# Making the state-space tables inside the convolution stage of a hybrid decoder layer

## The diff under test

The preparation moves from the state-space stage into the convolution stage. Its eleven loads are issued by SyncE at the start of that stage. ScalarE makes its part of the parameters between the diagonals of the taps and the first eviction; VectorE makes parameters and two sets of W tables ahead of the first norm, the other two after the merges of blocks 0 and 1. TensorE makes the transposes and maps in 24 units of four, two after each of the later channel tiles of blocks 1 to 4, in three more PSUM banks. Buffers that idle at the time hold the temporaries. Fourteen experts instead of 15 are cast in memory, 14 halves issued in each of the two stages; one more expert is cast as it is loaded. GpSimd makes the first two angle steps of the state-space stage before it issues its casts, and clears the carry maps after that.

```diff
-NCOPY = 15
+NCOPY = 14
 def copied(j):
-    return j >= 3 and j % 3 == 1
+    return 3 <= j < 3 * NCOPY + 3 and j % 3 == 1
+UNITS_GC = 6
+CONV_HALVES = 14
+def prep_sp(sp, d, c, t):
+    for tile, name in ((t.ldt, "ldt2"), (t.are, "are2"), (t.aim, "aim2"), (t.didx, "c_didx")):
+        sp.dma_start(out=tile[:], in_=d.I[name]).then_inc(t.prm_ld, 16)
+    for tile, name in ((t.bx1, "bx1"), (t.bx2, "bx2"), (t.cs0, "ct1"), (t.ct2, "ct2")):
+        sp.dma_start(out=tile[:], in_=d.I[name]).then_inc(t.mat_ld, 16)
+    for tile, name in ((t.par, "c_par"), (t.blk, "c_blk"), (t.swp, "c_swp")):
+        sp.dma_start(out=tile[:], in_=d.I[name]).then_inc(t.mask_ld, 16)
+def prep_params_act(act, c, t):
+    act.wait_ge(t.prm_ld, 64)
+    act.activation(t.dt, t.ldt, AF.Exp).then_inc(t.dt_ready, 1)
...
+def prep_unit_pe(pe, c, t, n):
+    gc, u = n // UNITS_GC, n % UNITS_GC
+    W, Wq = t.W[gc % 2], t.Wq[gc % 2]
+    if n == 0:
+        pe.wait_ge(t.cs_ready, 1)
+    pe.wait_ge(t.W_ready, 2 * gc + 2)
...
+    bank = t.pb[n % 3]
+    for x in range(4):
+        dd = 4 * (u % 2) + x
+        to = bank[:, x * 128:(x + 1) * 128]
+        if u < 4:
+            ins = pe.transpose(to, (W if u < 2 else Wq)[:, dd].rearrange("p g i -> p (g i)"), c.ident[:])
+        else:
...
+    ins.then_inc(t.unit_ready, 1)
 def conv_pool(pool, d, c, t):
-    cast_halves(pool, d, c, 0, 13)
+    cast_halves(pool, d, c, 0, CONV_HALVES)
 def conv_act(act, d, c, t):
...
+    prep_params_act(act, c, t)
     for bi in range(5):
         conv_evac_act(act, c, t, bi, 0)
         if bi >= 1:
             conv_mean_act(act, c, t, bi - 1)
         conv_evac_act(act, c, t, bi, 1)
         if bi >= 1:
+            prep_take_act(act, t, bi - 1)
             conv_silu_act(act, c, t, bi - 1)
 def conv_dve(dve, d, c, t):
...
+    ssm_params_dve(dve, c, t)
+    ssm_weights_dve(dve, c, t, 0)
+    ssm_weights_dve(dve, c, t, 1)
     for bi in range(5):
         conv_norm_dve(dve, c, t, bi)
+        if bi < 4:
+            prep_take_dve(dve, t, bi)
         conv_merge_dve(dve, c, t, bi)
+        if bi < 2:
+            ssm_weights_dve(dve, c, t, bi + 2)
 def conv_pe(pe, d, c, t):
         for m in range(1, 4):
             conv_taps_pe(pe, c, t, bi, m)
+            if bi >= 1:
+                prep_unit_pe(pe, c, t, UNITS_GC * (bi - 1) + 2 * (m - 1))
+                prep_unit_pe(pe, c, t, UNITS_GC * (bi - 1) + 2 * (m - 1) + 1)
 def ssm_pool(pool, d, c, t):
+    pool.wait_ge(t.cidx_ld, 16)
+    ssm_angles_pool(pool, c, t, 0)
+    pool.memset(t.Hst[:, :, 0:1], 0.0).then_inc(t.h_zero, 1)
+    ssm_angles_pool(pool, c, t, 1)
     pool.dma_start(out=t.wgl[:], in_=d.I["w_glu"].rearrange("p (k n) -> p k n", k=4)).then_inc(t.wgl_ld, 16)
+    cast_halves(pool, d, c, CONV_HALVES, 2 * NCOPY)
     pool.memset(t.CC[:], 0.0).then_inc(own.sem, own.up())
...
-    cast_halves(pool, d, c, 13, 2 * NCOPY)
...
 def ssm_pe(pe, d, c, t):
-    pe.wait_ge(t.cs_ready, 1)
-    for gc in range(4):
-        ssm_prep_pe(pe, c, t, gc)
-    pe.wait_ge(t.wp_taken, 8)
-    pe.wait_ge(t.wq_taken, 8)
     ssm_states_pe(pe, c, t, 0)
...
             # the convolution stage
+            prep_sp(sp, d, c, t)
             sp.wait_ge(c.cc_st, 32)
             conv_pool(pool, d, c, t)
```

More of the change, by code:

```diff
@@ new lines, in prep_params_act @@
+def prep_params_act(act, c, t):
+    act.wait_ge(t.prm_ld, 64)
+    act.activation(t.dt, t.ldt, AF.Exp).then_inc(t.dt_ready, 1)
+    act.wait_ge(t.xd_ready, 1)
+    act.activation(t.magd[:], t.xd, AF.Exp).then_inc(t.mag_ready, 1)
+    act.wait_ge(t.fd_ready, 1)
+    act.activation(t.sn, t.fd[:], AF.Sin, scale=TURN).then_inc(t.trig_ready, 1)
+    act.wait_ge(t.mag_ready, 1)
+    act.activation(t.fabs, t.fd[:], AF.Abs).then_inc(t.abs_ready, 1)
+    act.wait_ge(t.abs_ready, 1)
+    act.activation(t.cs, t.fabs, AF.Sin, scale=-TURN, bias=c.halfpi[:, :]).then_inc(t.trig_ready, 1)
@@ new lines, in prep_unit_pe @@
+def prep_unit_pe(pe, c, t, n):
[4 more added lines that the diff above has]
+    pe.wait_ge(t.W_ready, 2 * gc + 2)
+    if n >= 3:
+        g, v = (n - 3) // UNITS_GC, (n - 3) % UNITS_GC
+        if v < 2:
+            pe.wait_ge(t.wp_taken, 4 * g + 2 * v + 2)
+        elif v < 4:
+            pe.wait_ge(t.wq_taken, 4 * g + 2 * (v - 2) + 2)
+        else:
+            pe.wait_ge(t.T_taken, 2 * g + v - 4 + 1)
+    bank = t.pb[n % 3]
[4 more added lines that the diff above has]
+            ins = pe.transpose(to, (W if u < 2 else Wq)[:, dd].rearrange("p g i -> p (g i)"), c.ident[:])
+        else:
+            cs = t.cs0[:, gc * 8:(gc + 1) * 8, :].rearrange("p g i -> p (g i)")
+            ins = pe.matmul(to, W[:, dd].rearrange("p g i -> p (g i)"), cs, start=True, stop=(dd > 0))
+            if dd == 0:
+                ins = pe.matmul(to, c.ident[:], t.dgD[:, gc, :], start=False, stop=True)
+    ins.then_inc(t.unit_ready, 1)
@@ new lines, in prep_take_act, with prep_take_dve @@
+def prep_take_act(act, t, gc):
+    if gc == 0:
+        act.wait_ge(t.mask_ld, 48)
+    for u in range(2):
+        n = UNITS_GC * gc + u
+        act.wait_ge(t.unit_ready, n + 1)
+        for r in range(2):
+            act.activation(t.WP[:, gc, r, 4 * u:4 * u + 4, :], t.pb[n % 3][:].rearrange("p (d s) -> p d s", d=4), AF.Copy, scale=t.par[:, r:r + 1]).then_inc(t.wp_taken, 1)
+def prep_take_dve(dve, t, gc):
+    for u in range(2, 6):
+        n = UNITS_GC * gc + u
+        ds = slice(4 * (u % 2), 4 * (u % 2) + 4)
+        bank = t.pb[n % 3][:].rearrange("p (d s) -> p d s", d=4)
+        dve.wait_ge(t.unit_ready, n + 1)
+        if u < 4:
+            for r in range(2):
+                dve.tensor_scalar(t.WQ[:, gc, r, ds, :], bank, t.par[:, r:r + 1], None, ALU.mult).then_inc(t.wq_taken, 1)
+        else:
+            dve.tensor_tensor(t.T[:, gc, ds, :], bank, t.blk[:].unsqueeze(1).to_broadcast([128, 4, 128]), ALU.mult).then_inc(t.T_taken, 1)
@@ new lines, in ssm_params_dve @@
+def ssm_params_dve(dve, c, t):
+    own = t.dve_own
+    B3 = [128, L, G]
+    didx = t.didx[:].unsqueeze(2).to_broadcast(B3)
+    dve.wait_ge(t.prm_ld, 64)
+    dve.tensor_scalar(t.sgn2pi[:], c.sgn[:], TURN, None, ALU.mult)
+    dve.tensor_scalar(t.are, t.are, -1e-4, None, ALU.min).then_inc(own.sem, own.up())
+    dve.wait_ge(t.dt_ready, 1)
+    dve.wait_ge(own.sem, own.n)
+    dve.tensor_tensor(t.th[:], t.aim, t.dt, ALU.mult).then_inc(own.sem, own.up())
+    dve.tensor_tensor(t.t1[:], t.are, t.dt, ALU.mult).then_inc(own.sem, own.up())
+    dve.wait_ge(own.sem, own.n)
+    dve.tensor_tensor(t.xd, t.t1[:].unsqueeze(1).to_broadcast(B3), didx, ALU.mult).then_inc(t.xd_ready, 1)
+    dve.tensor_scalar(t.ki[:], t.th[:], 1.0 / TWO_PI, None, ALU.mult).then_inc(own.sem, own.up())
+    dve.wait_ge(own.sem, own.n)
+    dve.scalar_tensor_tensor(t.th[:], t.ki[:], -CW1, t.th[:], ALU.mult, ALU.add).then_inc(own.sem, own.up())
+    dve.wait_ge(own.sem, own.n)
+    dve.scalar_tensor_tensor(t.th[:], t.ki[:], -CW2, t.th[:], ALU.mult, ALU.add).then_inc(own.sem, own.up())
+    dve.wait_ge(own.sem, own.n)
+    dve.tensor_scalar(t.th[:], t.th[:], 1.0 / TWO_PI, None, ALU.mult).then_inc(own.sem, own.up())
+    dve.wait_ge(own.sem, own.n)
+    dve.tensor_tensor(t.fd[:], t.th[:].unsqueeze(1).to_broadcast(B3), didx, ALU.mult).then_inc(own.sem, own.up())
+    dve.wait_ge(own.sem, own.n)
+    dve.tensor_copy(t.kd, t.fd[:]).then_inc(own.sem, own.up())
+    dve.wait_ge(own.sem, own.n)
+    dve.tensor_tensor(t.fd[:], t.fd[:], t.kd, ALU.subtract).then_inc(t.fd_ready, 1)
+    dve.wait_ge(t.mat_ld, 64)
+    dve.tensor_scalar(t.cs0[:], t.cs0[:], c.sgn[:, 0:1], None, ALU.mult).then_inc(t.cs_ready, 1)
+    dve.tensor_tensor(t.den[:], t.are, t.are, ALU.mult).then_inc(own.sem, own.up())
+    dve.tensor_tensor(t.t1[:], t.aim, t.aim, ALU.mult).then_inc(own.sem, own.up())
+    dve.wait_ge(own.sem, own.n)
+    dve.tensor_tensor(t.den[:], t.den[:], t.t1[:], ALU.add).then_inc(own.sem, own.up())
+    dve.wait_ge(own.sem, own.n)
+    dve.reciprocal(t.den[:], t.den[:]).then_inc(own.sem, own.up())
+    for m in range(4):
+        dve.tensor_scalar(t.dgD[:, m, :], c.ident[:], c.vec4[:, V_D, m:m + 1], None, ALU.mult)
+    dve.wait_ge(t.mask_ld, 48)
+    dve.tensor_copy(t.swpb[:], t.swp[:])
+    dve.wait_ge(t.mag_ready, 1)
+    dve.wait_ge(t.trig_ready, 2)
+    dve.tensor_tensor(t.arr[:], t.magd[:], t.cs, ALU.mult).then_inc(own.sem, own.up())
+    dve.tensor_tensor(t.ai[:], t.magd[:], t.sn, ALU.mult).then_inc(own.sem, own.up())
+    dve.wait_ge(own.sem, own.n)
+    dve.tensor_scalar(t.ais[:], t.ai[:], c.sgn[:, 0:1], -1.0, ALU.mult, ALU.mult).then_inc(t.pow_ready, 1)
+    dve.tensor_scalar(t.t1[:], t.arr[:, 0, :], -1.0, None, ALU.add).then_inc(own.sem, own.up())
+    dve.wait_ge(own.sem, own.n)
+    dve.tensor_tensor(t.cfr[:], t.t1[:], t.are, ALU.mult).then_inc(own.sem, own.up())
+    dve.tensor_tensor(t.t2[:], t.ai[:, 0, :], t.aim, ALU.mult).then_inc(own.sem, own.up())
+    dve.tensor_tensor(t.cfi[:], t.ai[:, 0, :], t.are, ALU.mult).then_inc(own.sem, own.up())
```

(168 more changed lines are left out.)

9 lines of the change are left out of this document (4 added, 5 removed).

## The program it belongs to

```python
def layer(x, ...):
    n = rms_norm(x, g_norm_mix) * (1.0 + sc1) + sh1
    proj = n @ w_in
    ys, hr, hi = ssm_mixer(proj[..., :SSM_WIDTH], ...)
    yc, new_buf = conv_mixer(proj[..., SSM_WIDTH:], ...)   # 31 taps, layer norm, silu
    merged = jnp.concatenate([rms_norm(ys, g_out_ssm), rms_norm(yc, g_out_conv)], axis=-1) @ w_out
    x = x + gt1 * merged
    n2 = rms_norm(x, g_norm_ffn) * (1.0 + sc2) + sh2
    x = x + gt2 * hier_moe(n2, ...)                        # hid = silu(h @ w1[e]) * (h @ w3[e]); out += c * (hid @ w2[e])

def ssm_mixer(u, h0_re, h0_im, a_re, a_im, log_dt, b_re, b_im, c_re, c_im, d_skip, w_glu, b_glu):
    lam_re, lam_im, dt = jnp.minimum(a_re, -1e-4), a_im, jnp.exp(log_dt)[:, None]
    mag = jnp.exp(lam_re * dt)
    ab_re, ab_im = mag * jnp.cos(lam_im * dt), mag * jnp.sin(lam_im * dt)
    ...                                                    # coef = (A_bar - 1) / Lambda, bb = coef * b
    _, _, hr, hi = lax.associative_scan(_complex_affine_combine, (a_seq_re, a_seq_im, bu_re, bu_im), axis=1)
    ...                                                    # y = Re(C h) + D u, gelu, GLU
```

## Baseline

| what | value |
| --- | --- |
| time, median of 3 (lowest to highest) | 1696.98 us (1696.08 to 1701.25) |
| profiled execution, its span | 1695.67 us, 1694.1 us |
| TensorE busy in the span | 1239.0 us (73%) |
| VectorE, ScalarE, GpSimd busy | 784.4, 558.2, 447.6 us |
| 250 to 290 us (convolution) | TensorE busy 40.00 of 40, VectorE 18.52, ScalarE 14.70, DMA share 0.97 |
| 395 to 470 us (state-space, its beginning) | TensorE busy 18.67 of 75, VectorE 59.45, GpSimd 49.63, DMA share 0.65 |
| 500 to 550 us (state-space, its steps) | TensorE busy 18.24 of 50, VectorE 45.09, GpSimd 47.50, DMA share 1.02 |

### Profiler output for the unedited kernel

How to read it: one execution, slowest core, us unless ns; L and a number is a source line. 1 busy time by engine, 2 the same in 40 slices (tenths; PEclk the granted TensorE clock), 3 DMA queues, 4 the chain that set the end, 5 groups by cost and what they waited for, 6 DMA issues and landing times. The chain is left out here.

```text
span 1694.1 us, 23465 instructions; the slowest of 8 cores (1657.0 to 1694.1 us)
## 1 busy us (share of the span) xinstructions
PE 1239.0 (73%) x8386; PEld 766.9 (45%) x8386; DVE 784.4 (46%) x1058; ACT 558.2 (33%) x823; POOL 447.6 (26%) x390
## 2 busy tenths in 40 slices
...
GB/s 175 201 125 90 82 111 104 109 112 82 88 112 111 110 109 113 118 230 248 186 78 31 172 203 195 187 198 202 233 203 190 176 183 203 211 223 45 208 335 239
DMA packets 63002, 268.14 MB, mean 158 GB/s; under 512 B 27083, under 2 KB 27851, under 8 KB 49191
## 3 DMA queue, kind: packets, MB, share of 16 engines
...
## 5 line engine op out<-in xcount | busy, mean ns | idle before, releaser
L1597 PE MATMUL p_gup<-s_xT,s_wsl 128*128 128x256 bf16 x3072 | 349.3, 275 | 2.5 <-DVE s_xT L1568 2.5
L1597 PEld LDWEIGHTS p_gup<-s_xT,s_wsl 128*128 128x128 bf16 x3072 | 304.0, 99 | 53.3 <-issue 7.8
L1617 PE MATMUL p_dnp<-s_wsl,s_hid 128*128 128x512 bf16 x768 | 199.8, 400 | 56.9 <-ACT s_yo L1524 56.2
L1548 DVE TENSOR_TENSOR s_hid<-p_gup,s_sgs 128x512 bf16<-128x512 f32 x96 | 65.1, 690 | 206.1 <-ACT s_sgs L1511 204.1
L1426 POOL DMA_INDIRECT ys_scr<-s_yo,s_yrow_i x96 | 112.9, 1177 | 123.4 <-DVE s_yo L1561 102.4
L1617 PEld LDWEIGHTS p_dnp<-s_wsl,s_hid 128*128 128x128 bf16 x768 | 69.7, 100 | 162.6 <-issue 110.0
L1235 POOL DMA_INDIRECT s_w_out_b<-n_scr,s_xrow_i x96 | 100.9, 1051 | 79.2 <-PE p_tpx L1577 48.8
L561 PE MATMUL p_cps<-s_gluB,s_diag 128*128 128x512 bf16 x496 | 111.1, 385 | 12.4 <-DVE s_diag L539 12.4
L1511 ACT ACTIVATE s_sgs<-p_gup 128x512 f32<-128x512 f32 x96 | 55.7, 595 | 192.8 <-PE p_gup L1597 192.8
L1506 ACT CAST s_wsl<-s_wf 128x2560 bf16<-128x2560 f32 x32 | 74.4, 2326 | 133.7 <-DMA s_wf<-w,s_wrow_i 127.5
L1542 DVE CAST s_wsl<-s_wf 128x3584 bf16<-128x3584 f32 x32 | 64.7, 2022 | 111.8 <-DMA s_wf<-w,s_wrow_i 111.8
...
## 6 DMA issues: line engine op xcount, KB each, us to landing
...
```

The source lines that it names most:

```text
L1548: dve.tensor_tensor(t.hid[j % 2][:, 2 * q:2 * q + 2, :], t.gup[:, 2 * q:2 * q + 2, 256:512], t.sgs[:, 2 * q:2 * q + 2, :], ALU.mult).then_ ...
L1597: ins = pe.matmul(t.gup[:, n, x * 256:(x + 1) * 256], w[:, x * 4096 + k * DE + n * 128:x * 4096 + k * DE + (n + 1) * 128], t.xT[j % 2][:, ...
L1617: ins = pe.matmul(t.dnp[h][:], t.hid[j % 2][:, k, s * 128:(s + 1) * 128], w[:, W13 + k * D + h * 512:W13 + k * D + (h + 1) * 512], start=( ...
```

## Expected

TensorE was taken to pace the convolution stage, VectorE's preparation and then GpSimd's angles the state-space stage. The terms summed as 1697 + 186 + 8 - 38 + 2 = 1855 us; predicted 1852, range 1828 to 1874.

## Measured

The kernel now needs 7.7% more time.

The changed kernel takes 1831.23 us (median; 1821.36 to 1841.72), the kernel before beside it 1699.12 us: a ratio of 1.0767, 95% interval 1.0688 to 1.0846. It is slower by some 130 us. Runs in which one die shows a lower granted clock than the other and a longer time are left out of the times and ratios.

The account below looks back on a forecast made before the run.

Parts of the forecast that it names:

- the rival that the loads would be through in 10 us: Convolution stage: small loads win the engines before casts fill them, landing in some 10 us; time 1680 us; chance of faster 0.07.
- The delay in the convolution stage: Convolution stage: block 0 normalised at 430 instead of 244.65, 186 us late; inserted transposes add about 8 us.
- A step of this delay: Convolution stage: four parameter loads, 576 packets at 4.2 a microsecond, take some 135 us; ScalarE's first eviction waits for them.
- The mis-sized step: State-space stage: GpSimd's angle-step waits of 12.64 and 23.40 us go, plus a little at the start; about 38 us saved.
- a little at the start: State-space stage, its start: a small saving beyond the 36 us of GpSimd's waits, making about 38 us together.
- the change that was summed, +158: Whole kernel: 186 us late, 8 for transposes, 38 saved, 2 for the expert cast; 1697 becomes 1855 us.
- One expert less cast ahead: Expert stage: one expert more is cast while the experts run, costing some 2 us.
- The strongest way to the other side: Convolution stage: small loads land in some 10 us, preparation costs about 20 on busy TensorE; 1680 us; chance of faster 0.07.

## Afterwards

### Why the prediction was right

The forecast was 1852 us, between 1828 and 1874, slower; measured were 1831.23 us. The direction and the mechanism held. One term was mis-sized, and in another two errors cancelled.

- **The main cause.** Eleven small loads, issued together with fourteen casts of half an expert, took turns with the casts' 33 KB packets on the DMA engines: a load of 4 KB took 74.1 us to land, the last matrix 203.8, the last mask 205.0. ScalarE, VectorE and TensorE wait for them in program order, and the convolution stage grew from 192.1 to 385.5 us. When the casts were made to wait for the loads, and nothing else was changed, all loads landed within 10 us, the stage took 212.3 us and the kernel 1651.34 us, some 2% faster than the one before (1683.5 beside it). When the casts' packets were cut to 12 KB, the stage took 301.8 us and the kernel 1746.2.
- **Where this could be read beforehand.** In the state-space stage of the kernel before, a small store under the casts moved 84 packets in the 20 us in which the casts moved 84 of their own, 0.01 MB against 2.23 MB. Equal packets, not equal bytes: that spoke against the rival that the loads would be through in 10 us. The same trace has the price too: this store, of 16 KB, took 40.6 us from issue to landing, and the next one behind it 75.6. The Trainium skill, "DMA: Bandwidth & Descriptors", section "Queues, rings and completion order", states that each DMA engine goes round its queues and switches after a whole packet, typically of 9 to 17 descriptors. On the turns the trace agrees, with these counts and with 160 against 159 packets when the packets were smaller; but the packets that it counts hold one row of a load each (144 for a load of 128 rows, 16 of them more than its rows).
- **The delay in the convolution stage** was summed to 194 us (186 for VectorE's first layer norm, 8 for the inserted transposes that no wait hides); measured were +193.4. That it fits so well is luck, for two errors of some 5 us cancelled. Counted from the start of the stage, the first layer norm came 190.8 us later, and the stage behind it was 2.6 us longer, not 8. The casts ended near 412 us, not 408: 9.96 MB in 94 us, from which the forecast took 14.5 us for half an expert, make 14.8. The transposes do cost more where nothing else holds the stage up: with the loads first, the stage behind that norm was 15 us longer than before.
- **A step of this delay was wrong without harm.** The parameters were expected after 135 us and came after 75, for two of their four loads got in ahead of the casts. That did not matter, since the matrices and masks land last, at 414 to 417 us: when the parameters alone were brought ahead of the casts, the kernel took 1826.29 us.
- **The mis-sized step: 38 us saved in the state-space stage,** 36 of them GpSimd's waits for the tables of two angle steps, and "a little at the start". Measured were 55.8. The two waits went as forecast. But GpSimd also began its first angle step 2 us into the stage instead of 15, and its last one ended after 129 us instead of 178, 49 us sooner. In all it waited 41.6 us less up to there, and its own work took 9.4 us less (113.2 us instead of 122.6); three casts fewer to issue are 1.6 of these, the rest are the same instructions in less time, and why is not shown. The stage behind the steps was 6.6 us shorter, for a cause that was not traced. These 18 us are most of the 26 between the change that was summed, +158, and the measured one, +132.
- **One expert less cast ahead** was priced at 2 us; from the first expert matmul to the last the mean of the eight cores went from 620.6 to 620.9 us, so nothing that shows.
- **The strongest way to the other side,** loads that land in some 10 us and preparation that then costs 20, did not happen in this kernel. It came about when the casts waited for the loads: the loads landed in 10 us, and the convolution stage was 20 us longer than before.
